# Moving gather rows between the stages of a hybrid decoder layer on one core

**Profile.** How to read it: one execution, slowest core, us unless ns; L and a number is a source line. 1 busy time by engine, 2 the same in 40 slices (tenths; PEclk the granted TensorE clock), 3 DMA queues, 4 the chain that set the end, 5 groups by cost and what they waited for, 6 DMA issues and landing times.

```text
span 3852.7 us, 34961 instructions
## 1 busy us (share of the span) xinstructions
PE 2960.4 (77%) x8920; PEld 1531.1 (40%) x8920; DVE 2484.8 (64%) x5699; ACT 1298.7 (34%) x3333; POOL 1408.0 (37%) x1367
## 2 busy tenths in 40 slices
PE   8797967984886698889878887777778777765665
PEld 6655523431443355545434333333333333322222
DVE  0321217786776476656626888887877888788765
ACT  1212311221111244433324444443543444344333
POOL 0000003443675366556623333333333333333332
PEclk9997878997898699889989999999999999999999
DMA  7835145777998999888898999999999999999998
GB/s 291 267 133 197 56 203 197 239 269 266 350 348 316 340 343 339 326 308 305 333 362 329 404 410 415 415 407 421 401 409 418 414 408 409 419 407 415 419 412 349
DMA packets 274454, 1297.10 MB, mean 337 GB/s; under 512 B 27888, under 2 KB 63088, under 8 KB 180464
## 3 DMA queue, kind: packets, MB, share of 16 engines
q0 software_dynamic: 195120, 1073.83, 71.4%
q1 hardware_dynamic: 74384, 203.74, 14.2%
q10 hardware_dynamic: 4752, 17.30, 1.2%
HBM read 1231.07 MB, written 63.70 MB: 336 GB/s over the span
## 4 chain that ended last, share of the span: by engine, by line
DMA 31%; issue 8%; DVE 5%; PE 4%; ACT 3%; POOLq 0%; POOL 0%; DVEq 0%; SPq 0%; ACTq 0%
DMA s_ring<-peer_uv,s_expert 17%; DMA e_more_slots<-peer_uv,s_expert 10%; PE e_acc L503 2%; DVE e_part L427 1%; PE e_product L1860 1%; DMA e_more_slots<-peer_v,s_expert 1%; DMA s_scratch<-norm_final_row 1%; DMA next_h<-e_h 1%; DMA e_h<-norm_ffn_row 1%; DVE s_ring L394 1%; ACT L341 0%; ACT s_diagonal L324 0%; DVE e_top_at L1697 0%; DVE s_dots L394 0%; ACT s_gate L343 0%
## 5 line engine op out<-in xcount | busy, mean ns | idle before, releaser
L503 PE MATMUL e_acc<-s_ring,s_diagonal 128*128 128x512 f32 (+1 forms) x2168 | 899.3, 543 | 393.0 <-ACT s_diagonal L324 366.6
L394 DVE CUSTOM_DVE_ANT_0 s_ring<-s_ring,e_x_copy 128x1024 f32<-128x1024 f32 x548 | 667.5, 1218 | 223.4 <-DMA s_ring<-peer_uv,s_expert 215.5
L503 PEld LDWEIGHTS e_acc<-s_ring,s_diagonal 128*128 128x128 f32 x2168 | 396.0, 199 | 956.3 <-ACT s_diagonal L324 607.3
L278 POOL DMA_INDIRECT s_ring<-peer_uv,s_expert x462 | 438.2, 948 | 792.4 <-DVE e_part L427 558.3
L278 POOL DMA_INDIRECT s_ring<-peer_u,s_expert x331 | 383.9, 1160 | 475.6 <-DVE s_expert L1797 238.1
L503 PE MATMUL e_acc<-e_more_slots,s_diagonal 128*128 128x512 f32 (+1 forms) x948 | 375.9, 522 | 154.9 <-ACT s_diagonal L324 147.5
L278 POOL DMA_INDIRECT s_ring<-peer_v,s_expert x325 | 353.8, 1089 | 373.0 <-PE e_acc L503 100.3
L341 ACT ACTIVATE s_dots<-s_dots 128x1 f32<-128x1 f32 x704 | 142.2, 202 | 966.2 <-DVE s_dots L394 965.5
L324 ACT ACTIVATE s_diagonal<-s_ident,s_gate 128x128 f32<-128x128 f32 x949 | 371.0, 399 | 219.4 <-PE e_acc L503 99.9
L394 DVE CUSTOM_DVE_ANT_0 s_ring<-s_ring,s_x 128x1024 f32<-128x1024 f32 x245 | 299.4, 1222 | 109.1 <-DMA s_ring<-peer_u,s_expert 71.0
L278 POOL DMA_INDIRECT e_more_slots<-peer_uv,s_expert x231 | 217.5, 941 | 403.9 <-DVE e_part L427 273.5
(11 more groups left out here) (233 smaller groups left out, 3678.8 us busy)
## 6 DMA issues: line engine op xcount, KB each, us to landing
w_in_kept<-w_in SPq DMA_DIRECT2D x8, 1104.0 KB
w_in_gained<-w_in_kept SPq DMA_DIRECT2D x8, 1104.0 KB, 10.3
p_w_in<-w_in_gained SPq DMA_DIRECT2D x8, 1104.0 KB, 20.1
f_w_big<-w_mem_kv SPq DMA_DIRECT2D x4, 2048.0 KB, 19.2
f_w_big<-peer_w_q_t SPq DMA_DIRECT2D x2, 4096.0 KB, 17.9
peer_scores<-f_stage_s SPq DMA_DIRECT2D x16, 512.0 KB, 5.0
e_mem_scores<-mem_scores SPq DMA_DIRECT2D x2, 4096.0 KB, 14.8
e_mem_values<-mem_values SPq DMA_DIRECT2D x2, 4096.0 KB, 25.0
```

Of the source, the lines that this page charges most:

```text
L278: pool.indirect_dma_start(out=to, out_offset=None, in_=table, in_offset=bass.IndirectOffsetOnAxis(ap=self.expert[c % PICK_BUFFERS][:, k:k ...
L394: dve.tensor_tensor_reduce(row, row, x[:, :], 1.0, 0.0, ALU.mult, ALU.add, self.dots[:, k:k + 1]).then_inc(self.u_used, 1)
L503: last = pe.matmul(self.acc[:, at:to], self.diagonal[:, made % DIAGONALS, :], row[:, at:to], start=(n == group[0]), stop=(n == group[-1]))
```

**Old kernel.**

| | before |
|---|---|
| median time | 3838.88 us (3837.93 to 3848.43, 3 runs) |
| profiled execution: its time, and its span | 3854.53 us, 3852.7 us |
| busy share of the span: PE, DVE, ACT, POOL | 77%, 64%, 34%, 37% |
| bytes moved by DMA | 1297.10 MB, mean 337 GB/s |

**Task.**

```python
def chunk(xc):                                   # 128 tokens
    q = (xc @ w_q).reshape(C, Hh, 2, half)
    s = jnp.einsum('chpd,hpnd->chpn', q, sub_keys)
    top_s, top_i = lax.top_k(s, K)
    cand = top_s[:, :, 0, :, None] + top_s[:, :, 1, None, :]
    best_s, best_j = lax.top_k(cand.reshape(C, Hh, K * K), K)
    ...
    expert = ia * PEER_KEYS + ib                 # 128 picks for each token
    g = jax.nn.softmax(best_s, axis=-1)
    u = u_tab[expert]                            # a gathered row of 1024 for each pick
    a = jax.nn.gelu(jnp.einsum('cd,chkd->chk', xc, u), approximate=False)
    return jnp.einsum('chk,chkd->cd', g * a, v_tab[expert])
```

**Patch.** Three stage boundaries move. The first stage keeps 104 rows instead of 150; the projection has 160 (rows 104 to 264) instead of 150, the attention 320 (264 to 584) instead of 340, and the last stage 1464 instead of 1408. The ends of the first three choices move with the first boundary. The front of chunk 3 lies over 116 rows (584 to 700) instead of 65 (640 to 705). The fronts and choices behind it stay where they are. No work is added or removed.

```diff
 FIRST = 3
-FIRST_CHOICES = [45, 100, 150]
-PICK_FIRST, PROJECT_REST, ATTEND_REST = 150, 300, 640
+FIRST_CHOICES = [32, 68, 104]
+PICK_FIRST, PROJECT_REST, ATTEND_REST = 104, 264, 584
 STAGES = [(PICK_FIRST, "pe", D), (PROJECT_REST, "split", 0), (ATTEND_REST, "split", BANK), (len(ROWS), "pe", 3 * D // 4)]
-FRONTS = [(ATTEND_REST, 705), (712, 894), (914, 1148), (1170, 1404), (1426, 1660)]
+FRONTS = [(ATTEND_REST, 700), (712, 894), (914, 1148), (1170, 1404), (1426, 1660)]
 CHOICES = [(705, 860), (894, 1094), (1150, 1350), (1406, 1606), (1662, 1862)]
```

**Estimate beforehand.** DVE and chains between engines bind the first picks, DMA alone the steady last stage. First stage -36, projection +14, attention -28, last stage +41 sum to -9 us: 3830 us, 8 times in 10 within 3795 to 3862.

**Effect.** Change in run time: +0.25%.

| | before | after |
|---|---|---|
| median time | 3842.7 us (3836.82 to 3848.43, 12 runs) | 3852.53 us (3840.79 to 3859.51, 12 runs) |
| ratio after / before | | 1.0025, 95% interval 1.0013 to 1.0037 |
| profiled execution: time, span | 3854.53 us, 3852.7 us | 3845.37 us, 3843.5 us |

The change makes the kernel 0.25% slower, about 10 us. The forecast was 3830 us, 9 us faster; the measured time lies inside the stated range, but on the other side of no change. The two profiled executions stand the other way round than the medians: a single span can't be set against another when the difference is 10 us.

The account below looks back on a forecast made before the run.

Parts of the forecast that it names:

- the first stage is bound by DVE and the chains between engines, and saves 36 us: First stage: 46 rows fewer remove 23 dot products, 28 us of DVE work, plus some waits; 36 us off.
- the projection pays 14 us for ten more rows: Projection: five u and five v rows more on DVE, at 1.3 to 1.5 us a row; 14 us more.
- the attention saves 28 us: Attention: 20 rows fewer are 10.5 MB, 31 us at 333 GB/s; 28 us taken off.
- the opening costs 77 us, less 36 for a hole that the rows fill: Last stage's opening: 56 more rows cost 77 us, less 36 because they fill most of a hole; 41 us more.
- some 30 us: Last stage's opening: time in which chunk 3's front on PE and its waits hold rows back, DMA at 345 GB/s.
- The face value of 77 us: Last stage: 56 more rows priced at the steady 1.37 us a row, 77 us.
- PE nearly has room for the rows: Last stage's opening: PE gets 28 more v rows, which its idle 41 us can nearly hold.
- The fear named in the prediction: Last stage: front's waits don't shrink, full 77 us paid, about 3866 us; slower by over 0.3% was given 0.23.

Follow-up runs that it names:

- the boundary at row 276: Kernel before with stage boundaries at rows 126, 276, 596 instead of 150, 300, 640, so row 277 falls just inside the attention: 3827.6 us, ratio 0.9964.
- the boundary at row 280: Kernel before with stage boundaries at rows 130, 280, 600 instead of 150, 300, 640, so row 277 falls just inside the projection: 3842.8 us, ratio 1.0016.

**Why the prediction was wrong.**

The main cause of the measured outcome: a row costs more in the last stage than it saved in the first stage. The change takes 46 rows out of the first stage and 20 out of the attention and puts 10 into the projection and 56 into the opening of the last stage (from the end of the attention to the first dot product of chunk 3). The opening grew by 53 us, 0.95 us a row, and what follows it did not change; the first stage shrank by 31 us, 0.67 us a row. Four other kernels with other numbers of moved rows bear this out: in all of them a row more made the last stage 0.89 to 1.00 us longer, and where rows left the first stage, one row less made it 0.69 to 0.80 us shorter. Moving the 46 rows alone, with the other two stages' numbers of rows kept, made the kernel 0.48% slower (interval 0.27% to 0.69%); moving the 20 rows out of the attention alone made it 0.69% faster (0.48% to 0.9%). The change holds a losing move and a winning move, and together they came out 0.25% slower.

Point by point, each length the mean of two profiles of either kernel unless another kernel is named:

- The prediction said: the first stage is bound by DVE and the chains between engines, and saves 36 us. The binding fits: each dot product still costs 1.21 us, DVE is busy 250 of 291 us after, and DMA falls to 203 GB/s there. The size was 5 us too high: 30.7 us, so 23 dot products of 1.21 us (28 us) and hardly any of the waits that were to go with them.
- It said: the projection pays 14 us for ten more rows. It paid nothing (-0.7 us). DMA moved 350 GB/s in it after and 334 before, so there was room in it before. Chunk 0's end, a chain of loads and a store at row 277, also left this stage when the boundary went from 300 to 264. Whether that paid for the rows is not shown: with the end just inside or just outside, four rows apart, the projection with 150 rows took 321.0 and 302.5 us, but with the 46 rows moved alone it took 314.0 us without the end, and before 309 us with it.
- It said: the attention saves 28 us. It saved 17 us. With the 20 rows moved alone it saved 38 us; in the change, chunk 0's end moved in, and DVE waited 20 us for its two loads. In the pair of kernels four rows apart the attention took 622.8 us without it and 639.8 us with it. The prediction did not see that a boundary also moves events that are tied to row numbers. That the sum still came out near is luck: projection and attention together were to give 14 us and gave 18, by two errors that cancel.
- It said: the opening costs 77 us, less 36 for a hole that the rows fill. This is the step that failed. Chunk 3's front (its memory attention and key scores) does leave DMA idle, and more rows beside it do fill that: the rate in the opening rose from 357 to 394 GB/s. But against the steady 409 GB/s only 31 us of DMA time were free before, and 11 us still are after, so 20 us were filled. The prediction had counted "some 30 us" of hole and then took off 36, more than the hole it had named. The cost was 53 us instead of 41. The face value of 77 us was a little high as well: by bytes alone the 56 rows are 72 us. Why the rest of the hole stays open is not shown; the prediction held that PE nearly has room for the rows, and in one piece of 30 us of the weak middle PE is busy throughout while DMA moves 303 GB/s (before) or 356 GB/s (after).

The mis-sized terms give 12 us in the opening and 5 us in the first stage, less 4 us in the two stages between and 2 us by which the stream begins earlier: from -9 us to +3 us, which is what the profiles show. The medians show +10 us, with an interval from 5 to 14 us. The 7 us between are not located. The profiled executions of before lie 3 us above its median on average, those of after 4 us below theirs, and the attention of before alone took 666.7 us in one and 653.2 us in the other, while the opening repeated within 2 us; so the 7 us probably lie ahead of the opening.

The parts don't add up either: alone they give +18 and -26 us, together +10. The kernel with the 46 rows moved alone was 17 us longer in its profile, of which the first and the last stage account for 8; its projection and attention, with as many rows as before, were 16 us longer and its stream began 6 us earlier, and neither is explained. The kernel with the 20 rows moved alone, the fastest of all, keeps chunk 0's end well inside the projection, 23 rows ahead of the boundary, as the kernel before does: its projection and attention took 930.5 us, and 942 to 944 us in the two kernels with the same numbers of rows and the end within three rows of the boundary. That is one profile of each, and this difference stays open.

The fear named in the prediction, that the hole stays and the full 77 us are paid, did not come true. A third of it did: the 53 us paid lie 12 us above the 41 expected and 24 below the 77.

The Trainium skill bears on the opening. In "DMA: Bandwidth & Descriptors", section "Anatomy of one DMA — SWDGE (gpsimd) path", it fits a DMA's time with a fixed part and a part that grows with its bytes at 436 GB/s. The fullest of the stretches read here, 2050 to 2157 us of the changed kernel, ran at 418 GB/s with a DMA share of 1.01, and a single piece of 30 us in the kernel before (1930 to 1960 us) at 438 GB/s with a share of 1.03. So the traces come up to that figure and not clearly above it, and little is left above the steady 409.

Not tried: the change with chunk 0's end put back into the projection while the first stage keeps 104 rows, and the last stage's opening with less work on PE. Which wait makes the projection 18 us longer with that end at its last rows isn't settled: only about 10 us of DVE's waits for its two loads are seen there.

**What to carry to other kernels.**

When work is moved between stages, price it at both ends by what is free in the stretch that takes it: its length times the share by which its DMA rate falls short of the steady one. Take that as the most that can be had for nothing; here 20 of 31 us were. Look also at what else is tied to the place that moves, here a chunk's end with its chain of loads. And when stages pay differently for one kind of work, time each move alone: one of the two moves tied together here was worth 21 to 26 us alone, and the other hid it.

**What was not expected of the hardware.**

Two loads of half a megabyte, the final gain and the next h, took DVE's time very differently by where they fell. With the chunk's end at the second row of the attention, beside the attention's own first loads, DVE waited 15.1 and 15.2 us for them; in the projection 4.8 and 4.7 us. The load itself took longer: that of the final gain landed 16.8 us after its issue in the attention, and 6.4 us after it in the kernel before, where it falls into the projection. DVE, with the boundary at row 276 first:

```profile
1244.51 1.28 DVE L483 SCALAR_TENSOR_TENSOR s_scratch<-s_h,s_end_stat,s_scratch 128x1024 f32<-128x1024 f32 x1 [15.13 <-DMA s_scratch<-norm_final_row]
1260.98 0.75 DVE L401 SCALAR_TENSOR_TENSOR s_h<-s_ring,s_gate,s_h 128x512 f32<-128x512 f32 x1 [15.18 <-DMA s_h<-next_h]
```

and with the boundary at row 280:

```profile
1234.51 1.28 DVE L483 SCALAR_TENSOR_TENSOR s_scratch<-s_h,s_end_stat,s_scratch 128x1024 f32<-128x1024 f32 x1 [4.85 <-DMA s_scratch<-norm_final_row]
1240.49 1.28 DVE L401 SCALAR_TENSOR_TENSOR s_h<-s_ring,s_gate,s_h 128x1024 f32<-128x1024 f32 x1 [4.70 <-DMA s_h<-next_h]
```

The Trainium skill, "DMA: Bandwidth & Descriptors", section "Queues, rings and completion order", says that each DMA engine goes round its queues packet by packet; a load that shares the engines with several others then takes longer, and these waits agree with that. No run here isolates it.
